# Delta heads: 32x32 diagonal blocks turned by VectorE block transposes in SBUF instead of TensorE transposes through PSUM

### What does this kernel compute?

```python
def gated_delta_scan(q, k, v, g, beta):
    ...
    lower = jnp.where(strict, jnp.einsum('nbhid,nbhjd->nbhij', k_beta, kc) * decay, 0.0)
    t_inv = lax.linalg.triangular_solve(lower + eye, eye, lower=True, unit_diagonal=True)
    u = t_inv @ v_beta
    w = t_inv @ (k_beta * jnp.exp(g_cs)[..., None])
    qk = jnp.einsum('nbhid,nbhjd->nbhij', qc, kc) * decay
    ...
    def step(state, inp):
        v_new = u_i - w_i @ state
        o_i = q_i @ state + qk_i @ v_new
        state = state * l_i[..., None, None] + jnp.swapaxes(k_i, -1, -2) @ v_new
        return state, o_i
    ...
# even layer: SSD heads and delta heads, then one output projection
return jnp.concatenate([y_a, y_b_grp], axis=-1) @ w_out
```

### Which lines change?

Two turns of 32x32 diagonal blocks move to VectorE. In the preparation, TensorE turned eight whole 128x128 triangles into PSUM and ScalarE copied their diagonal blocks to SBUF; now four VectorE transposes, one for each block row, write the turned blocks to SBUF. The three backward units need no turn and stay with ScalarE. In the finish, TensorE turned eleven 128x128 tiles `x`, ScalarE copied them to `xt`; now `xt` is zeroed once and four VectorE transposes write its diagonal blocks. The later slots of the finish come one or two numbers earlier, and the rotation of its two PSUM banks is shorter by three uses.

```diff
@@ prepare_products (TensorE)
-            pe.wait_ge(delta.s_nf, 3 * h)
+            pe.wait_ge(delta.s_km, 3 * h)
             pe.wait_ge(delta.s_exp, NQ * h)
...
-    def rows(g):
-        if g == 0:
-            pe.wait_ge(delta.s_km, h * 3 + 3)
-        else:
-            pe.wait_ge(delta.s_exp, NQ * h + 2)
-        pe.wait_ge(delta.s_nt, NQ * h + g + 1)
-        for k in range(4):
-            last = pe.transpose(delta.ps[:, b0 + row_bank(h, g), k * P:(k + 1) * P], delta.nt[rn_][:, 4 * g + k, :], delta.ident[:, :])
-        last.then_inc(delta.s_pnf, 1)
...
-            (9, between, 0), (10, between, 1), (13, between, 2), (13, rows, 0), (15, rows, 1)]
+            (9, between, 0), (10, between, 1), (13, between, 2)]
@@ prepare_functions (ScalarE)
-            (14, exps, 2), (14, diagonal_out, 0), (15, diagonal_out, 1), (16, diagonal_out, 2),
-            (17, store_blocks), (20, load_blocks)]
+            (14, exps, 2), (16, diagonal_out), (17, store_blocks), (20, load_blocks)]
@@ prepare_masks (VectorE)
+    def diagonal_turned():
+
+        if h > 0:
+            dve.wait_ge(delta.s_lo, h * 16)
+        dve.wait_ge(delta.s_nt, NQ * h + 2)
+        for b in range(NB):
+            q = slice(b * B, (b + 1) * B)
+            last = dve.transpose(delta.diagonal[q, 0:NT, :], delta.nt[rn_][q, 0:NT, q])
+        last.then_inc(delta.s_nd, 1)
     return [(5, masked, 0), (6, masked, 1), (7, masked, 2),
-            (11, decayed, 0), (12, decayed, 1), (15, decayed, 2)]
+            (11, decayed, 0), (12, decayed, 1), (14, diagonal_turned), (15, decayed, 2)]
@@ finish (TensorE)
-                    def turned(q):
-                        d, u0, u1 = QUADS[q]
-                        b = bank(TURNED + q)
-                        pe.wait_ge(s_x, h * NB + NB)
-                        for k in range(u1 - u0):
-                            last = pe.transpose(ps[:, b, k * P:(k + 1) * P], x[:, u0 + k, :], ident[:, :])
-                        last.then_inc(s_pxt, 1)
...
-                        pe.wait_ge(s_xt, h * NQ + q + 1)
+                        pe.wait_ge(s_xt, h + 1)
...
-                    return [(6, turned, 0), (7, turned, 1), (8, turned, 2), (10, m5t, 0), (11, m5t, 1), (12, m5t, 2),
-                            (13, u5, 0), (14, u5, 1), (15, u5, 2), (17, t5, 0), (18, t5, 1),
-                            (20, y6_, 0), (21, y6_, 1), (23, u6, 0), (24, u6, 1)]
+                    return [(8, m5t, 0), (9, m5t, 1), (10, m5t, 2),
+                            (12, u5, 0), (13, u5, 1), (14, u5, 2), (16, t5, 0), (17, t5, 1),
+                            (19, y6_, 0), (20, y6_, 1), (22, u6, 0), (23, u6, 1)]
@@ finish (ScalarE)
-                            (7, turned_out, 0), (8, turned_out, 1), (9, turned_out, 2),
-                            (11, y5_out, 0), (12, y5_out, 1), (13, y5_out, 2),
-                            (21, y6_out, 0), (22, y6_out, 1), (24, u6_out, 0), (24, u6_out, 1)]
+                            (9, y5_out, 0), (10, y5_out, 1), (11, y5_out, 2),
+                            (20, y6_out, 0), (21, y6_out, 1), (23, u6_out, 0), (24, u6_out, 1)]
@@ finish (VectorE)
+                    def turned():
+
+                        dve.wait_ge(s_x, h * NB + NB)
+                        for b in range(NB):
+                            q = slice(b * B, (b + 1) * B)
+                            last = dve.transpose(xt[q, :, q], x[q, :, q])
+                        last.then_inc(s_xt, 1)
...
-                    return [(2, off_diagonal), (14, u5, 0), (15, u5, 1), (16, u5, 2), (18, t5, 0), (19, t5, 1)]
+                    return [(2, off_diagonal), (7, turned), (13, u5, 0), (14, u5, 1), (15, u5, 2), (17, t5, 0), (18, t5, 1)]
```

More of the change, by code:

```diff
@@ L253, in __init__ @@
         self.s_qk = self.sem("qk_done")
-        self.s_pnf = self.sem("pnf")
+        self.s_nd = self.sem("diagonal_turned")
         self.s_nf = self.sem("diagonal_done")
@@ L271, in column @@
     return mem[name][:, t, c:c + 1]
-def row_bank(h, g):
-    return 2 if g == 0 else (NQ * h + 1) % 2
 def query_quads(Q):
@@ L297, in prepare_products @@
 def prepare_products(pe, delta, h, b0):
-    r, rn_ = h % KEEP if h is not None else 0, h % NTS if h is not None else 0
+    r = h % KEEP if h is not None else 0
     def turned(g):
@@ L374, in exps, with diagonal_out @@
                        ACT.Exp).then_inc(delta.s_exp, 1)
-    def diagonal_out(g):
-        if g == 0 and h > 0:
+    def diagonal_out():
+        if h > 0:
             act.wait_ge(delta.s_lo, h * 16)
[L380 to L385, removed]
+        act.wait_ge(delta.s_nt, NQ * h + NQ)
         for b in range(NB):
             q = slice(b * B, (b + 1) * B)
-            last = act.activation(delta.diagonal[q, units, :], src[q, :, q], ACT.Copy)
+            last = act.activation(delta.diagonal[q, NT:, :], delta.nt[h % NTS][q, NT:, q], ACT.Copy)
         last.then_inc(delta.s_nf, 1)
@@ L393, in store_blocks @@
             act.wait_ge(delta.s_li, h * 32)
-        act.wait_ge(delta.s_nf, 3 * h + 3)
+        act.wait_ge(delta.s_nf, h + 1)
+        act.wait_ge(delta.s_nd, h + 1)
         act.dma_start(delta.low_d[:, :, :, :].rearrange("x b r k -> (b r) x k"), delta.diagonal).then_inc(delta.s_lo, 16)
@@ L639, in phase_front @@
         BEGIN_AT = (4, 10)
-        PE_SLOTS = {0: (0, 4), 1: (4, 8), 3: (8, 12), 4: (12, 14), 5: (14, 16)}
+        PE_SLOTS = {0: (0, 4), 1: (4, 8), 3: (8, 12), 4: (12, 14)}
         ACT_SLOTS = {0: (0, 4), 1: (4, 8), 3: (8, 12), 4: (12, 15), 5: (15, 18), 6: (18, 24)}
@@ L1587, in phase_gdn @@
         s_x = sem("x_done")
-        s_pxt = sem("pxt")
         s_xt = sem("xt_done")
@@ L1630, in col @@
             return column(mem, name, t, c)
-        TURNED, M5T, U5, T5, Y6, U6, USES = 0, NQ, 2 * NQ, 3 * NQ, 3 * NQ + 2, 3 * NQ + 4, 3 * NQ + 6
+        M5T, U5, T5, Y6, U6, USES = 0, NQ, 2 * NQ, 2 * NQ + 2, 2 * NQ + 4, 2 * NQ + 6
         def use_bank(h, use):
@@ L1638, in read @@
         def read(h, use):
-            for first, sem_, n in ((U6, s_u6, 2), (Y6, s_y6, 2), (T5, s_t5, 2), (U5, s_u5, NQ), (M5T, s_y5, NQ), (0, s_xt, NQ)):
+            for first, sem_, n in ((U6, s_u6, 2), (Y6, s_y6, 2), (T5, s_t5, 2), (U5, s_u5, NQ), (M5T, s_y5, NQ)):
                 if use >= first:
@@ L1687, in _ @@
                 pool.memset(mask5[:, :], 0.0)
-                pool.memset(x[:, :, :], 0.0).then_inc(s_pre, 1)
+                pool.memset(x[:, :, :], 0.0)
+                pool.memset(xt[:, :, :], 0.0).then_inc(s_pre, 1)
                 pool.wait_ge(s_pre, 1)
@@ L1881, in out @@
                         return do
-                    turned_out, y5_out = out(xt, s_pxt, s_xt, TURNED), out(y5, s_py5, s_y5, M5T)
+                    y5_out = out(y5, s_py5, s_y5, M5T)
                     def y6_out(d):
```

### Where does the old version spend its time?

One profiled execution on the slowest core, in us unless ns is written; L12 is line 12 of the kernel. 1 busy time (PEld: TensorE's weight loads), 2 busy tenths in 40 slices (PEclk: granted clock), 3 DMA queues, 4 the chain that ended last, 5 costly groups with the idle time before them and its releaser, 6 DMA issues. The chain is left out here.

```text
span 1588.3 us, 21054 instructions; the slowest of 8 cores (1561.4 to 1588.3 us)
## 1 busy us (share of the span) xinstructions
PE 1368.3 (86%) x7851; PEld 1185.9 (75%) x7851; DVE 787.7 (50%) x1611; ACT 637.9 (40%) x1232; POOL 595.6 (37%) x702
## 2 busy tenths in 40 slices
PE   6699698989979987688887876969999997997996
PEld 6699698888979887577776765868898995773443
DVE  3866789788787653466664444152122135131001
ACT  4544445656343676455553323233333332131100
POOL 0001526454432047887776008544555552000000
PEclk9899899999989998799997867979999998957999
DMA  7234243232411634222322014414333320932760
GB/s 236 77 107 131 73 133 112 75 123 68 152 53 60 181 95 115 56 55 55 67 44 41 1 43 179 178 53 159 118 126 128 132 80 34 340 129 106 290 239 13
DMA packets 124970, 177.11 MB, mean 112 GB/s; under 512 B 49974, under 2 KB 107990, under 8 KB 113734
## 3 DMA queue, kind: packets, MB, share of 16 engines
q1 hardware_dynamic: 78918, 153.44, 30.3%
q10 hardware_dynamic: 45952, 22.34, 4.8%
HBM read 154.35 MB, written 21.41 MB: 111 GB/s over the span
## 5 line engine op out<-in xcount | busy, mean ns | idle before, releaser
L1472 DVE SCALAR_TENSOR_TENSOR begun<-begun 128x128 f32<-128x128 f32 (+1 forms) x664 | 276.7, 486 | 11.5 <-ACT begun L1188 9.3
L111 PE MATMUL ps<-in_xh,in_wh 128*128 128x330 f32 (+3 forms) x752 | 252.8, 338 | 12.6 <-DVE in_wl L1311 12.6
L112 PE MATMUL ps<-in_xl,in_wh 128*128 128x330 f32 (+3 forms) x752 | 243.7, 326 | 0.0
L113 PE MATMUL ps<-in_xh,in_wl 128*128 128x330 f32 (+3 forms) x752 | 243.2, 325 | 0.0
L2279 POOL TENSOR_TENSOR l_wl<-raw,l_wh 128x2048 fp32r<-128x2048 f32 x26 | 120.4, 4632 | 97.1 <-ACT l_wh L2427 97.1
L111 PEld LDWEIGHTS ps<-in_xh,in_wh 128*128 128x128 f32 (+2 forms) x752 | 142.7, 190 | 13.4 <-DVE in_wl L1311 12.6
L112 PEld LDWEIGHTS ps<-in_xl,in_wh 128*128 128x128 f32 (+2 forms) x752 | 143.2, 190 | 0.8
L2533 DVE TENSOR_TENSOR xown<-xown_t 128x384 f32<-128x384 f32 x32 | 46.6, 1456 | 195.6 <-ACT xown_t L2455 195.4
L113 PEld LDWEIGHTS ps<-in_xh,in_wl 128*128 128x128 f32 (+2 forms) x752 | 142.3, 189 | 0.3
L464 POOL TENSOR_TENSOR begun<-begun,gd_tmp 88x126 f32<-88x126 f32 (+22 forms) x217 | 94.9, 437 | 17.0
L1320 DVE TENSOR_TENSOR in_wl<-raw,in_wh 128x2048 fp32r<-128x2048 f32 (+1 forms) x26 | 61.1, 2351 | 77.6 <-ACT in_wh L1119 77.6
(11 more groups left out here) (378 smaller groups left out, 3102.1 us busy)
## 6 DMA issues: line engine op xcount, KB each, us to landing
l_w<-arg_w SPq DMA_DIRECT2D x16, 2048.0 KB, 7.9
raw<-arg_w_in SPq DMA_DIRECT2D x25, 1024.0 KB, 6.9
raw<-arg_w SPq DMA_DIRECT2D x21, 1024.0 KB, 4.8
scr<-begun ACTq DMA_DIRECT2D x52, 256.0 KB, 2.4
l_raw<-arg_w SPq DMA_DIRECT2D x11, 1024.0 KB, 5.0
xt<-rows SPq DMA_DIRECT2D x8, 768.0 KB, 9.7
raw<-arg_w_out SPq DMA_DIRECT2D x6, 1024.0 KB, 7.6
xt<-scr SPq DMA_DIRECT2D x11, 512.0 KB, 5.3
```

The source lines that it names most:

```text
L111: pe.matmul(out, wh, xh, start=first, stop=False)
L112: pe.matmul(out, wh, xl, start=False, stop=False)
L113: return pe.matmul(out, wl, xh, start=False, stop=last)
L1472: ins = dve.scalar_tensor_tensor(out=out, in0=src, scalar=weight(v, j), in1=out, op0=ALU.mult, op1=ALU.add)
```

### What were the times without the change?

| | before |
|---|---|
| time, three executions | 1593.91 us median, 1582.27 to 1680.61 us |
| profiled execution, slowest core | 1588.3 us (cores 1561.4 to 1588.3 us) |
| TensorE busy | 1368.3 us (86%) |
| VectorE busy | 787.7 us (50%) |
| ScalarE busy | 637.9 us (40%) |
| GpSimd busy | 595.6 us (37%) |
| delta phase | about 620 to 940 us of the span |

### Faster or slower?

Change in run time: +2.4%.

The kernel became slower: the ratio to the kernel before is 1.024 (95% interval 1.017 to 1.031). The median of five executions is 1642.55 us, against 1593.91 us before. The profiled execution took 1614.79 us (slowest core 1613.1 us, before 1588.3 us).

What follows compares the result with a forecast made beforehand. The prediction took a two-stage loop through GpSimd's inversion to bound the kernel, GpSimd's idle time capping the gain at 27 us. From near 1590 us, 9 us over six stages and some 3 us elsewhere gave 1578 us, range 1562 to 1595.

Steps and rivals of the forecast that it cites:

- The loop: Delta heads: two stages through GpSimd's inversion take 70.80 us; only 22.36 us, placing of inverses to next block store, change.
- a bound on the gain: Six delta-head stages: GpSimd's idle time, 4.6 us each, is the ceiling, 27 us, so over 2% faster is unlikely.
- The sum: Placing to store, delta heads: some 4 to 6 us taken out, 3 net, 1.5 us a stage, 9 over six stages.
- The rate: VectorE's added transposes: 0.47 us for 352 columns and 0.34 us for 256, four each, 3.2 us per head.
- The strongest way to the other side: VectorE transposes at half rate or delaying GpSimd: 3 to 6 us a head, 1610 us; slower by over 2%: 0.05.
- the heads begun in the front and from the tail: Outside the six delta stages, heads begun in the front and the tail stages add some 3 us of gain.

### Why was the prediction wrong?

**The main cause.** The change also gave the finish's products slot numbers one to two lower, as if the turned inverse `xt` were ready sooner. TensorE works in a fixed order, so the first group of products came to stand ahead of the recurrence's product of the same step and waited 4.95 us there for VectorE, which makes `xt` only behind its mask products. The last group of second products came ahead of the recurrence's keys and waited 3.81 us there for a PSUM bank; about half of this is transposes of the preparation ahead of the read-out, for with the finish's part of the change alone it was 1.9 us. With all the old numbers, and the transposes still on VectorE, the ratio fell from 1.024 to 1.008 (1.005 to 1.012) and the delta phase from 348.8 to 327.2 us, against 315.1 us before. So 21.6 of the 33.7 us that the phase lost are the cost of the new slots.

How these 21.6 us split between the two waits is not settled: with only the first products back at their old slots the phase took 342.0 us, with only the rest back 341.7 us (against 347.3 us on the same four cores). The halves give back 6.8 and 5.6 us, both give 21.6.

**A wait that the data did not ask for.** The first two groups of products, 16 instructions a stage, read `x` and not `xt`; only the third group, for the backward units, reads `xt`. In both kernels all three wait for the semaphore of `xt`. At the old, late slots this cost nothing; at the early ones it is the 4.95 us, although `x` had been placed by 781.96 us and TensorE fell idle at 783.76. Early slots with a wait for `x` alone in the first two groups were not tried, so the loss is shown for early slots with this wait, and not for early slots as such.

**The rest of the loss.** 4.3 us came from 2.2 us of transposes standing ahead of the recurrence's update in VectorE's order: putting them behind it took the phase from 327.2 to 322.9 us. The remaining 7.8 us are about what the preparation's transposes cost alone (phase 322.2 us, 7.1 us over before): 1.78 us of them stand ahead of the read-out of the bank and of the last decay, which gates the store of the blocks. That the two are the same cost is argued from their size. In that place they cost more than the eight transposes on TensorE and the copies on ScalarE that they replace. Whether this last part is order or bulk of work was not tried.

**The loop.** The prediction read the stage as a loop over two stages through GpSimd's inversion, in which only the 22.4 us from the placing of the inverses to the next store of blocks would change. The interval was a good one to watch: 22.5 us with a period of 35.7 before, 31.3 us with 42.6 after. But GpSimd left the loop. Its wait for new blocks went from 4.6 to 15.6 us (one stage of the slowest core of each kernel), and in four middle stages of one core (core 6) the inverses had landed 3.8 to 7.2 us before they were placed, against 0.1 to 1.6 us before the change. A stage after the change is as long as the engines' own in-order work with its waits. GpSimd's idle time was read as a bound on the gain, and it is none on a loss.

**The sum.** The step that failed is the net gain on that interval: of some 4 to 6 us taken out, 3 net per pass of the two-stage loop, 1.5 us a stage, 9 us over six stages. The removed work was counted rightly (ScalarE's busy time fell by 28.6 us over the kernel) and credited to the interval as if it were on its chain, and of the 3.2 us added on VectorE 1 to 3 us were charged against it. No term stood for TensorE waiting, with the recurrence behind it, longer than the added work itself lasts. Measured, the interval became 8.8 us longer and a stage 6.9 us. Busy time removed says nothing of what the next instruction in line then waits for.

**The slots.** The prediction costed the operations that left and came and did not judge the renumbering, though the diff shows it. With the order of slots written out beside the timeline of before, it could have been seen. In the kernel before, in the stage whose inverses are placed at 766.92 us, the last mask products (L426) and the recurrence's product (L1797) stand so:

```profile
770.94 1.38 DVE L426 SCALAR_TENSOR_TENSOR begun<-ps,beta,lt 128x128 f32<-128x128 f32 x5
...
772.45 0.39 PE L1797 MATMUL ps<-gd_ovn,gd_khat 128*128 128x128 f32 x2
```

The mask products kept VectorE busy to 772.3 us, the recurrence's product started at 772.45, and `xt` would have needed some 2 us more of VectorE.

**The rate.** 0.47 and 0.34 us per transpose were estimated, 0.534 and 0.435 us measured, 3.88 us per head instead of 3.2. That term was short by a fifth and is not the cause. The Trainium skill, in "Vector Engine (DVE) Microarchitecture Reference", section 3.8, says that the transpose sustains one element per cycle per lane. The two lengths measured show a constant rate, 99 ns for 96 more columns; how long a cycle is, no run here shows.

**The strongest way to the other side.** It was named as transposes at half the rate or a GpSimd held up by them, for 1610 us. Neither happened: the rate is above, and GpSimd's subtractions of the inversion took 403 ns on the mean, against 437 before, and its products 399 against 392. The side was foreseen, its mechanism was not.

**What held in part.** Some 3 us were expected from the heads begun in the front and from the tail. The phase started 4.5 us earlier, and 4.0 us with the preparation's part alone. But with all the old slots, and the same front, it started at 623.5 us as before, so the profiles do not settle this gain. From the last placing to the last output it is 67.1 us instead of 68.8.

**VectorE's transpose against TensorE's.** The Trainium skill, in "VectorE: DVE Perf Modes", section "Rules for kernel authors", calls VectorE's transpose the fastest for 32x32 blocks. For the operation the trace agrees: the four of a head take 2.1 us, against 2.1 us of TensorE's transposes and 1.6 us of ScalarE's copies. For the kernel no version here that turned the inverse on VectorE was faster than before, the best at 1.006. The Trainium skill, in "TensorE: Matmul & The Clock Gate", section "Step-by-step: what each phase is for", says that matmuls stay in program order. The trace agrees: the recurrence's product behind the waiting one started at 790.55 us, although its operand was written by 783.72 us.

### What carries over to other kernels?

When an operation moves to another engine, ask first where its result stands in that engine's order, and then what stands behind its consumer on the consumer's engine: an early slot for a product is a gain only if what it waits for is there, and otherwise it holds back everything after it, here a recurrence. Check too that it waits only for what it reads. Move the operation and keep the schedule in one step, and shift slots in another, measured by itself. The idle time of the engine that closes a loop bounds what a change can gain, not what it can lose: here 4.6 us a stage were the bound that the prediction read, and the stage grew by 6.9 us.

### What did the runs show beyond this?

The products behind the wait also ran slower. In the 96 first products that read `x` the mean was 343 ns, against 276 with the old slots (core 3, six stages): some take 275 ns each and some 421, and TensorE's busy time on them rose from 11.8 to 17.6 us. The granted clock tells why. In one stage (core 6) it was 1.00 from 781 to 784 us, TensorE then stood idle for 4.95 us, and from 788.7 to 793 us it was 0.50, the level of 1.2 GHz, which slowed the recurrence's products too. Not all of this is new: in the kernel before, the transposes of `x` in the same stretch took 334 ns on the mean on the same core, again a mix of short and long ones. Over the cores the granted clock from 660 to 880 us was 0.86 to 0.92 before and 0.81 to 0.86 after.

The two halves of the renumbering did not add: 6.8 and 5.6 us returned alone, 21.6 together. The clock may be a part of this. From 700 to 860 us it was 0.89 to 0.95 before, 0.87 to 0.92 with all the old slots, and between 0.81 and 0.88 with the new ones and with either half of them put back. But with the finish's part of the change alone, all slots new, it was 0.86 to 0.90, and the phase still took 339.7 us, so the clock is at most a part. No run separates the clock's share from that of the waits.
